# Norms of a two-layer attention trunk: sums of squares per token before the transposes, norm pieces in quarters, and a last norm applied after the turn

**Profiler page.** One profiled execution on the slowest core, in us unless ns is written; L12 is line 12 of the kernel. 1 busy time (PEld: TensorE's weight loads), 2 busy tenths in 40 slices (PEclk: granted clock), 3 DMA queues, 4 the chain that ended last, 5 costly groups with the idle time before them and its releaser, 6 DMA issues.

```text
span 1321.6 us, 22286 instructions
## 1 busy us (share of the span) xinstructions
PE 1223.2 (93%) x8824; PEld 1107.6 (84%) x8824; DVE 728.3 (55%) x1376; ACT 440.3 (33%) x1169; POOL 36.2 (3%) x16
## 2 busy tenths in 40 slices
PE   4599999999999998899979999999999999889996
PEld 3598888888888887789969889888888888678995
DVE  5935546556466555734493554555546645573347
ACT  4313324333344342521131332333334333352113
POOL 1200000000000000000040000000000000000001
PEclk7699999999999997899979999999999989789997
DMA  4511101011012111042311101101101211104203
GB/s 163 201 49 32 28 22 33 19 31 33 18 39 62 30 43 39 15 148 65 129 64 49 33 18 32 33 17 33 33 18 39 59 33 39 43 6 157 65 0 127
DMA packets 101685, 69.29 MB, mean 52 GB/s; under 512 B 37824, under 2 KB 95168, under 8 KB 101584
## 3 DMA queue, kind: packets, MB, share of 16 engines
q1 hardware_dynamic: 100720, 66.55, 17.2%
q10 hardware_dynamic: 864, 1.32, 0.3%
HBM read 49.82 MB, written 12.71 MB: 47 GB/s over the span
## 4 chain that ended last, share of the span: by engine, by line
PE 82%; DVE 9%; ACT 4%; issue 3%; DMA 1%; SPq 0%; ACTq 0%; DVEq 0%
PE psum L728 38%; PE psum L733 18%; PE psum L781 7%; PE psum L810 6%; PE psum L793 6%; DVE mix L1198 2%; PE psum L842 2%; PE psum L872 1%; PE psum L879 1%; DMA w_raw<-in_w_out 1%; PE psum L854 1%; DVE dvT L1261 1%; PE psum L690 1%; DVE WH L1246 1%; DVE PT L1194 1%
## 5 line engine op out<-in xcount | busy, mean ns | idle before, releaser
L728 PE MATMUL psum<-UH,WH 128*128 128x384 f32 (+2 forms) x1632 | 551.5, 338 | 22.5 <-DVE WH L1246 10.4
L728 PE MATMUL psum<-UL,WH 128*128 128x384 f32 (+2 forms) x1632 | 535.4, 328 | 0.0
L733 PE MATMUL psum<-UH,WL 128*128 128x256 f32 (+2 forms) x1616 | 526.6, 326 | 0.9 <-DVE WL L1250 0.9
L728 PEld LDWEIGHTS psum<-UH,WH 128*128 128x128 f32 x1632 | 316.4, 194 | 36.8 <-DVE WH L1246 12.5
L728 PEld LDWEIGHTS psum<-UL,WH 128*128 128x128 f32 x1632 | 317.0, 194 | 0.5
L733 PEld LDWEIGHTS psum<-UH,WL 128*128 128x128 f32 x1616 | 312.0, 193 | 1.9 <-DVE WL L1250 1.8
L1093 ACT ACTIVATE PT<-psum 128x512 f32<-128x512 f32 (+5 forms) x260 | 116.7, 491 | 35.0 <-PE psum L793 18.3
L1084 ACT ACTIVATE X<-psum 128x264 f32<-128x264 f32 (+9 forms) x240 | 91.2, 432 | 77.1 <-PE psum L781 76.6
L1330 DVE TENSOR_TENSOR_SCAN X<-X,stick 16x16 f32<-16x16 f32 (+5 forms) x144 | 100.4, 737 | 24.8 <-ACT X L1084 24.4
L793 PE MATMUL psum<-ident,X 128*128 128x128 f32 x576 | 91.2, 283 | 3.7 <-ACT Vn L1047 2.7
L1333 DVE TENSOR_TENSOR_SCAN X<-X 128x352 f32<-128x352 f32 (+4 forms) x96 | 86.3, 939 | 7.5 <-ACT X L1084 7.5
(11 more groups left out here) (140 smaller groups left out, 1125.5 us busy)
## 6 DMA issues: line engine op xcount, KB each, us to landing
w_raw<-in_w_in SPq DMA_DIRECT2D x36, 512.0 KB, 3.8
h_spill<-X SPq DMA_DIRECT2D x16, 520.0 KB, 6.1
X<-h_spill SPq DMA_DIRECT2D x16, 520.0 KB, 5.7
w_raw<-in_w_in SPq DMA_DIRECT2D x32, 256.0 KB, 3.7
w_raw<-in_w_out SPq DMA_DIRECT2D x16, 256.0 KB, 3.1
w_raw<-in_w_out SPq DMA_DIRECT2D x32, 128.0 KB, 3.5
out<-X SPq DMA_DIRECT2D x6, 512.0 KB, 3.0
vT<-dvT SPq DMA_DIRECT2D x40, 50.0 KB, 2.0
```

The lines of the kernel that those rows point to most:

```text
L728: pe.matmul(bank[:, 0:width], WH[:, j % 2, k, :], u[:, k, chunk_uses(c)], start=(k == 0 and u is UH), stop=False)
L733: ins = pe.matmul(bank[:, 0:width], WL[:, j % 2, k, :], UH[:, k, chunk_uses(c)], start=False, stop=(k == KT - 1))
```

**Old kernel.**

| | before |
|---|---|
| median of 3 runs | 1322.46 us |
| profiled execution: its own time, its span | 1323.66 us, 1321.6 us |
| PE busy | 1223.2 us (93%) |
| DVE busy | 728.3 us (55%) |
| ACT busy | 440.3 us (33%) |
| POOL busy | 36.2 us (3%) |
| PE busy from 0 to 50 us of the span | 22.1 us |
| mean granted TensorE clock | 0.947 |

**Task.**

```python
# D_MODEL = 1024, SEQ = 1024, N_META = 16, DEPTH = 2, float32
def rmsnorm(x, g):
    y = x * rsqrt(mean(x * x, axis=-1, keepdims=True) + 1e-6)
    return y * g

def hybrid_layer(h, pos, norm_g, w_in, w_out, sinks):
    u = rmsnorm(h, norm_g)
    proj = einsum('bld,de->ble', u, w_in)          # 1024 -> 3328
    ...                                            # stick-breaking and sliding-window attention, gated
    return h + einsum('ble,ed->bld', mix, w_out)   # 1024 -> 1024

def reference(x, meta_tokens, norm_g, w_in, w_out, sinks, final_norm_g):
    h = concatenate([meta_tokens, x], axis=1)      # 1040 tokens
    for l in range(DEPTH):
        h = hybrid_layer(h, pos, norm_g[l], w_in[l], w_out[l], sinks[l])
    return rmsnorm(h, final_norm_g)[:, N_META:]
```

**Patch.** At the start ACT squares each token block as it lands, before it is transposed, and sums it along its free side into one number per token. Root and refinement work on these numbers (4 or 5 columns), DVE multiplies them with an identity matrix, and PE spreads the diagonals over all partitions with ones; DVE scales with the result out of PSUM. Weight tiles 0 and 1 are loaded after token blocks 2 and 3. Scaling, high and low parts come in quarters (two rows of X each), all low parts on DVE, and the first projection waits for a quarter at a time. POOL keeps one operation, the low part of weight tile 0. Behind the second layer nothing is scaled in X: PE multiplies each token block of X with a diagonal of the final norm weights, which turns it and applies the weights; sums of squares per token go through small matmuls; and the token's factor is applied in the copies out of PSUM. These steps stand between the last projections. ACT's wait for the written `h_spill` in q is now `if p == 0`.

```diff
...
+def norm_pieces(c, ahead):
+    sc, hi, lo = ([(kind, c, part, ahead) for part in range(4)] for kind in ("scale", "high", "low"))
+    return sc[:2] + hi[:1] + lo[:1] + sc[2:3] + hi[1:2] + lo[1:2] + sc[3:] + hi[2:3] + lo[2:3] + hi[3:] + lo[3:]
+IN_GROUPS = [(0, 4), (4, 9)]
+def start_steps(proj_of):
+    T, S, C = ([(kind, b) for b in range(BLOCKS)] for kind in ("in_turn", "in_square", "in_copy"))
+    c0, c1, c2 = (norm_pieces(c, 0) for c in range(3))
+    v, g = proj_of("v", 0), proj_of("g", 0)
+    steps = [S[0], T[0], C[0], S[1], T[1], C[1], S[2], T[2], C[2], ("split_w", 0), S[3], T[3]]
+    steps += [("in_root", 0), ("in_refine", 0), ("in_diag", 0), ("in_row", 0), C[3], T[4], T[5]]
+    spread = {c0[0]: [S[4]], c0[2]: [S[5]], c0[5]: [S[6]], c0[8]: [S[7]], c0[10]: [S[8]]}
+    for step in c0:
+        steps += [step] + spread.get(step, [])
+    steps += [C[4], C[5], ("in_root", 1), ("in_refine", 1), ("in_diag", 1), ("split_w", 1)] + v[0]
+    steps += [T[6], ("in_row", 1), T[7], C[6]]
+    spread = {c1[1]: [C[7]], c1[6]: g[0] + [T[8]], c1[8]: [C[8], ("in_diag", 2), ("in_row", 2)]}
+    for step in c1:
+        steps += [step] + spread.get(step, [])
+    steps += v[1] + c2[:4] + g[1] + c2[4:] + v[2] + g[2]
+    return steps
...
-            start = [("norm", 1, 0), ("high", 1, 0), ("low", 1, 0)] + v[0] + [("norm", 2, 0)] + g[0]
-            start += [("high", 2, 0), ("low", 2, 0)]
+            if first:
+                return [start_steps(lambda kind, p: {"v": v, "g": g}[kind])] + q + k
+            start = [("norm", 1, 0)] + norm_pieces(1, 0) + v[0] + [("norm", 2, 0)] + g[0] + norm_pieces(2, 0)
             return [start, v[1] + g[1], v[2] + g[2]] + q + k
         return v + q + k + g
...
+    steps = [("split_w", 0), ("split_w", 1)] * (not first) + flat(sb_unit(0))
     window = swa_fill()
     for p in range(PAIRS):
...
         if c == 2 and j + 2 < TILES:
             steps.append(("split_w", j + 2))
-        if (i, c) == (KT - 2, 1):
-            steps += [("norm", 0, 1), ("high", 0, 1)]
-        if (i, c) == (KT - 1, 1):
-            steps.append(("low", 0, 1))
+        if not last and (i, c) == (KT - 2, 1):
+            steps += [("norm", 0, 1)] + norm_pieces(0, 1)[:5]
+        if not last and (i, c) == (KT - 1, 1):
+            steps += norm_pieces(0, 1)[5:]
+        if last:
+            steps += out_steps(i, c)
     return steps
-STEPS = layer_steps()
+def out_steps(i, c):
+    def blocks(first, end):
+        return [(kind, b) for b in range(first, end) for kind in ("out_turn", "out_copy")]
+    return {(2, 0): [("out_gains",)],
+            (KT - 2, 1): [("out_sum", 0), ("out_root", 0)],
+            (KT - 1, 1): blocks(1, 4),
+            (KT - 2, 2): [("out_sum", 1), ("out_root", 1)] + blocks(4, 7),
+            (KT - 1, 2): [("out_turn", 7), ("out_sum", 2), ("out_root", 2), ("out_copy", 7)] + blocks(8, 9)}.get((i, c), [])
+LAYER_STEPS = [layer_steps(l == 0, l + 1 == DEPTH) for l in range(DEPTH)]
+STEPS = LAYER_STEPS[-1]
...
-        wl_made = Tally(sem("wl_made"), TILES, 2)
-        h_ready = Tally(sem("h_ready"), KT * 3, KT * 3)
...
+        def in_bank(use):
+            return banks[4 + use % 4]
+        def in_numbers(i):
+            return small[:, i // 2, 9 * (i % 2):9 * (i % 2) + BLOCKS]
+        def in_diagonal(c):
+            first, last = IN_BLOCKS[c]
+            return PT[:, c, 0:128 * (last - first)].rearrange("p (b n) -> p b n", n=128)
...
+        def staged_out(b):
+            return [cosT[:, 0:D], sinT[:, 0:D], kv_stage[:, 0, 0:D], kv_stage[:, 1, 0:D], vT[:, 1:1 + D],
+                    PT[:, 0:2, :].rearrange("p a n -> p (a n)"), PT[:, 2:4, :].rearrange("p a n -> p (a n)"),
+                    w_raw[:, 0, :, :].rearrange("p k n -> p (k n)")][b - 1]
+        def out_bank(b, half):
+            return banks[4 + 2 * (b % 2) + half]
+        def out_numbers(i):
+            return small[:, 0, 8 * i:8 * i + BLOCKS - 1]
+        def squares_of(c):
+            first, end = OUT_BLOCKS[c]
+            return z_bank[:, c % 2, 0:16 * (end - first)].rearrange("q (b n) -> q b n", n=16)[:, :, 0]
         block = ctx.enter_context(nc.Block())
...
@@ -613,6 +676,9 @@
             sp.dma_start(ident[:], ident_d).then_inc(ident_in, 16)
             for b in range(BLOCKS):
                 sp.dma_start(staged_in(b), x[128 * (b - 1):128 * b, :] if b else meta).then_inc(x_in[b], 16)
+                if b in (2, 3):
+                    for to, source in w_parts(0, b - 2):
+                        sp.dma_start(to, source).then_inc(w_landed[b - 2].sem, 16)
...
-                    sp.wait_ge(h_ready.sem, h_ready.at(l, H_AT[i, 2] - KT * 3))
+                    if l == 0:
+                        sp.wait_ge(in_copied_a, BLOCKS)
+                        sp.wait_ge(in_copied_v, BLOCKS)
+                    else:
+                        sp.wait_ge(h_ready.sem, h_ready.at(l - 1, H_AT[i, 2]))
                     t = OUT_ORDER[i]
...
-            for i in range(BLOCKS - 1):
-                sp.wait_ge(out_ready_a, OUT_COPIES[i][0])
-                if OUT_COPIES[i][1]:
-                    sp.wait_ge(out_ready_v, OUT_COPIES[i][1])
-                sp.dma_start(out[128 * i:128 * (i + 1), :], staged_out(i)).then_inc(out_stored, 16)
+            for b in range(1, BLOCKS):
+                sp.wait_ge(out_ready_a, b)
+                sp.wait_ge(out_ready_v, b)
+                sp.dma_start(out[128 * (b - 1):128 * b, :], staged_out(b)).then_inc(out_stored, 16)
...
+            def in_turn(b):
                 pe.wait_ge(x_in[b], 16)
                 nq = n_queries(b)
                 for half in range(2):
                     use = 2 * b + half
-                    if use >= 2:
-                        pe.wait_ge(in_copied_a if use % 2 == 0 else in_copied_v, use // 2)
+                    if use >= 4:
+                        pe.wait_ge(in_copied_a if half == 0 else in_copied_v, b - 1)
                     for i in range(4):
                         t = 4 * half + i
-                        ins = pe.transpose(t_bank[use % 2][:, i * nq:(i + 1) * nq],
+                        ins = pe.transpose(in_bank(use)[:, i * nq:(i + 1) * nq],
                                            staged_in(b)[:, 128 * t:128 * t + 128], ident[0:nq, 0:nq])
                     ins.then_inc(in_turned, 1)
-                if b == LAST_BLOCK[0] + 2:
-                    pe.wait_ge(consts_made, 3)
-                    norm(0, 0, 0)
+            def in_rows(c):
+                pe.wait_ge(in_diag, c + 1)
+                if c == 2:
+                    pe.wait_ge(u_scaled.sem, u_scaled.at(0, KT))
+                first, last = IN_BLOCKS[c]
+                for b in range(first, last):
+                    nq, a = n_queries(b), q_start(b) - CHUNKS[c][0]
+                    ins = pe.matmul(z_bank[:, c % 2, a:a + nq], ones[0:nq, :], in_diagonal(c)[0:nq, b - first, 0:nq],
+                                    start=True, stop=True)
+                ins.then_inc(in_row, 1)
             for l in range(DEPTH):
...
                         pe.wait_ge(wh_made.sem, wh_made.at(l, j + 1))
-                    if j == 0:
-                        pe.wait_ge(ul_made_v.sem, ul_made_v.at(l, c + 1))
-                        pe.wait_ge(ul_made_g.sem, ul_made_g.at(l, c + 1))
-                        pe.wait_ge(uh_made.sem, uh_made.at(l, 2 * (c + 1)))
                     bank = proj_slot(PROJ_AT[step])
                     width = CHUNKS[c][1]
                     if j == IN_TILES:
                         pe.wait_ge(ml_made.sem, ml_made.at(l, max(split_count(c, part, True) for part in range(4))))
                     for k in range(KT):
+                        if j == 0 and k % 2 == 0:
+                            pe.wait_ge(ul_made.sem, ul_made.at(l, 4 * c + k // 2 + 1))
                         for u in (UH, UL):
                             pe.matmul(bank[:, 0:width], WH[:, j % 2, k, :], u[:, k, chunk_uses(c)],
                                       start=(k == 0 and u is UH), stop=False)
-                        if k == 0 and c == 0 and j:
+                        if k == 0 and c == 0:
                             pe.wait_ge(wl_made.sem, wl_made.at(l, j + 1))
-                        if c or j:
-                            ins = pe.matmul(bank[:, 0:width], WL[:, j % 2, k, :], UH[:, k, chunk_uses(c)],
-                                            start=False, stop=(k == KT - 1))
-                    if c == j == 0:
-                        pe.wait_ge(wl_made.sem, wl_made.at(l, 1))
-                        for k in range(KT):
-                            ins = pe.matmul(bank[:, 0:width], WL[:, 0, k, :], UH[:, k, chunk_uses(0)],
-                                            start=False, stop=(k == KT - 1))
+                        ins = pe.matmul(bank[:, 0:width], WL[:, j % 2, k, :], UH[:, k, chunk_uses(c)],
+                                        start=False, stop=(k == KT - 1))
...
+                def out_sums(c):
```

(211 more changed lines are left out.)

113 lines of the change are left out of this document (28 added, 85 removed).

**Effect.** Faster: a run takes 2.7% less time than it did.

The changed kernel takes 1286.95 us (median of 4 runs, 1284.64 to 1289.34); the kernel before took 1322.47 us beside it (4 runs). The ratio is 0.9731 with a 95% interval of 0.9702 to 0.9761: faster by 35.5 us. The profiled execution has a span of 1287.5 us against 1321.6 us, 34.1 us less; it is the longest of the four.

The account below looks back on a forecast made before the run. PE was taken to bound the kernel's unchanged middle, with waits for norms elsewhere. Gains of 20 to 25, 3 to 5 and 8 to 11 us summed to 31 to 41, taken as 37: 1285 us, range 1274 to 1299 (8 in 10).

Parts of the forecast that it names:

- The start is held back by VectorE's reductions; v's first projection moves to about 18 us: Start: reductions (5.53 us for the first chunk) hold back transposes and projections; dropping them starts v's first projection at about 18 us.
- What ends last at the start is the spill of X and the third weight tile behind it, so q starts at 52 to 57 us, a gain of 20 to 25 us: Start: last copy into X at 35 to 40 us, then spill issue and third weight tile, some 15 us, before q.
- Between the layers quarters remove most of the 4.3 us wait, and low parts on VectorE give some back; 3 to 5 us: Between the layers: PE waits 4.3 us for chunk 1's low part and 2.2 us for a late addition; gain 3 to 5 us.
- At the end two blocks, a copy and a store stay behind, about 7.6 us; six turned blocks delay the last projections by 10.8 us; gain 8 to 11 us: End, 22.9 us before: scaling goes; two blocks (3.6 us), copy and store (about 4 us) stay; six turns delay projections 10.8 us.
- The way to a slower kernel: Whole kernel: loaded DVE and PE's short pieces at half clock lose the savings, turns cost 10.8 us; 1333 us, chance 0.02.
- the 37 us taken: Whole kernel: total gain chosen from the 31 to 41 us sum of start, between-layers and end gains.

**Why the prediction was right: 1285 us forecast, 1287 us measured, with wrong steps on the way and some luck in the sum.**

**The main cause.** The change gains 35.5 us (1322.5 to 1287.0 us; 34.1 us in the spans), because TensorE waits less for norms (29 of the 34.1 us are idle time of TensorE; the rest is busy time, at a slightly higher mean clock): 17.7 us of it at the start, 5.9 us between the layers, 7.6 us at the end, and 2.9 us of scatter in the unchanged bodies. The largest single cost found is VectorE's three reductions over eight rows at the start. With them put back alone into the changed kernel, q's first result came 9.6 us later and the kernel took 1299.9 us (a ratio to the old kernel of 0.9802 against 0.9731); with them shortened alone in the old kernel, it came 11.3 us earlier and the ratio was 0.9899. Two more parts of the change act at the start: waiting for whole chunks instead of quarters cost 7.1 us, and taking GpSimd's work away from the old kernel gained 3.6 us. The three sum to more than 17.7 us; they were measured in different kernels, and each shortens the same chain. The new order of loads and transposes at the start was not tried alone, and neither was the new last norm at the end: that it made most of the 7.6 us there is read from the rows only.

**"The start is held back by VectorE's reductions; v's first projection moves to about 18 us": right.** It started at 20.16 us, after 46.70 us before. The Trainium skill, page "VectorE: DVE Perf Modes", section "Rules for kernel authors", calls `tensor_reduce` the slowest VectorE operation and advises to consider restructuring. The trace agrees: one read 3200 elements a partition in 5.53 us, 1.73 ns each, against 1.39 ns for each element scaled (3200 in eight operations, 4.45 us) and 1.14 ns for each subtracted (1600 in 1.82 us).

**"What ends last at the start is the spill of X and the third weight tile behind it, so q starts at 52 to 57 us, a gain of 20 to 25 us": wrong.** The spill was issued at 38.13 us, inside the 35 to 40 us forecast. But q's first matmul ran at 59.90 us (77.63 us before), behind g's last projection and without a wait. What set it was chunk 2: VectorE and ScalarE took up its pieces only behind their work for v and g of chunk 1, in program order, and TensorE waited 1.9 and 0.4 us for two of them and had a granted clock of 0.82 from 40 to 60 us. With chunk 2's pieces listed ahead, the clock there was 0.96, q's first matmul ran at 54.84 us and its result came 4.1 us earlier, though the spill stayed where it was; then VectorE waited 4.07 us for the weight tile, which cost TensorE 0.9 us. So the transfer was the next limit, and not the first. The gain was 17.7 us: the step that failed is the one that named the last wait, and it left out the order on the engines that feed TensorE.

**"Between the layers quarters remove most of the 4.3 us wait, and low parts on VectorE give some back; 3 to 5 us": about the size (5.9 us), wrong reason.** Giving all low parts to VectorE did not cost, it made most of the gain. In the old kernel, with GpSimd's work moved to VectorE in halves and nothing else changed, this stretch fell from 54.25 to 49.83 us, 4.4 us, the wait of 4.3 us for chunk 1's low part fell to 0.9 us, and the kernel took 1313.2 us against 1325.3 us. The old trace shows why: beside GpSimd's subtractions, VectorE's refinements that read two SBUF operands took 2.14 and 2.64 us instead of 0.56 us, while the one with an operand in PSUM took 0.55 us in both; an addition of squares beside GpSimd took 3.51 us instead of 0.55 us. The price of an engine's help was read off its own row and not off its neighbour's. Waiting for whole chunks instead of quarters in the changed kernel cost 0.6 us there, less than the 1.5 us by which the same code varies, so a gain by quarters is not shown.

**"At the end two blocks, a copy and a store stay behind, about 7.6 us; six turned blocks delay the last projections by 10.8 us; gain 8 to 11 us": two terms were near, their sum was wrong, and the gain came out as 7.6 us.** From the last addition to the end it took 9.0 us. Turning six blocks took TensorE 11.1 us, but the stretch before the last addition grew by 6.4 us only (15.55 to 21.9 us): TensorE's idle time in it fell from 2.5 us to nothing, with a wait of 2.2 us for a late addition in it, and its other work took 10.75 us instead of 13.0, at a granted clock of 1.00 where it had been 0.89. That 10.8 us came so near is luck: it was read from 8 matmuls a block at a granted clock of 0.67, and the changed kernel runs 16 a block at 1.00. The stated terms give 22.9 - 7.6 - 10.8 = 4.5 us, not 8 to 11; with the measured ones it is 13.9 - 6.35 = 7.6 us. That unread high and low parts went away at the end explains at most 1.5 us of it: dropped alone from the old kernel they shortened the end by that much in the trace, and gave a ratio of 0.9994 (0.998 to 1.0007).

**The way to a slower kernel** needed short pieces at half clock to eat the savings. From 20 to 30 us, where quarters arrive one by one, the granted clock was 1.00; it was 0.66 there when TensorE waited for a whole chunk. The short pieces helped the clock.

**The total.** 20 to 25 us came out as 17.7, 3 to 5 as 5.9, 8 to 11 as 7.6; the sum of 31.2 us lies at the low edge of 31 to 41 us and 6 us under the 37 us taken. The bodies' scatter of 2.9 us in these two traces made it 34.1 us, and in the medians the gain is 35.5 us. The forecast of 1285 us came within 2 us partly by this luck; without it, 31.2 us would still have given 1291 us, inside the stated range.

**What to carry to other kernels.**

When a norm feeds TensorE, sum each token along the free side as it lands and feed the first projection in pieces: a chain through one engine is shortened by all three of less work, less waiting for the whole, and TensorE's queue moving on to what the next piece needs. Before work is put on GpSimd as free help, look at VectorE's rows beside it: an operation that grows from 0.56 to 2.64 us there is the price. And when a large wait is removed, walk the program order of every engine to find the next one, instead of naming the nearest large transfer.

**What the runs showed of the hardware.**

VectorE beside GpSimd seems not to slow in proportion but to stand still. The refinement that started at 674.53 us, 1.0 us after GpSimd's first subtraction, ended 2.14 us later; the next one took 2.64 us beside the second subtraction (two in 5.42 us); both took 0.56 us with GpSimd idle. Each time the excess, 1.6 and 2.1 us, is about the rest of one GpSimd operation (1.7 and 2.2 us; GpSimd's two took 2.71 and 2.75 us). An addition that started 0.9 us after a subtraction of 4.01 us took 3.51 us, and 0.55 us without one; at the start of the old kernel the same two refinements took 2.15 and 2.60 us. The Trainium skill, page "SBUF — State Buffer", section "Who interferes with whom", says that a VectorE operation with two SBUF inputs contends with a GpSimd operation that reads SBUF, because the two engines share a pair of ports under an exclusive lock, and that the order of issue decides which of them is blocked. The trace agrees, also in the operation with one operand in PSUM, which kept its 0.55 us.

GpSimd was slower at the work itself too: a subtraction of 128x1600 took it 4.01 us and VectorE 1.82 us. VectorE does both halves in 3.64 us, so by these rows the help was worth little even without the block.

The old kernel's granted clock was 0.50 (1.2 GHz) from 30 to 50 us, with TensorE busy 3.16 and 4.95 us of each 10, and v's first projection began at that level (0.54 us for a 128x400 matmul, 0.34 us later at full clock); in the new one the clock was 1.00 (2.4 GHz) from 20 to 30 us, with TensorE busy 8.68 us.
